# The last gate-and-up unit of 14 experts as an unsplit float32 product from its raw buffer

## The diff under test

In each heavy turn but those of the first three experts and the last, 14 in all, the eighth unit of gate and up is no longer split. TensorE multiplies it from the raw buffer in float32, by a float32 copy of the matching 128 rows of x (`x_last`), which ScalarE makes one turn earlier. ScalarE and VectorE do a tiny instruction in that unit's place, so that their counts stay as they were. The next load into that buffer (the second unit of the light expert) waits for the product of the unit.

```diff
+        x_last = asq
...
-            def load_turn(i, e, e_before):
+            def load_turn(i, e, e_before, after_heavy=False):
                 for k in range(KT):
+                    if k == 1 and after_heavy:
+                        sp.wait_ge(unit_used, 12 * i + (MAIN - 12 + 8))
                     gate_up_unit(e, k, k + 8, 12 * i + (MAIN + k - RAWS + 1))
...
-            with sp.Fori(0, (E - 4) // 2) as p:
+            load_turn(3, expert_at(3), expert_at(2))
+            load_turn(4, expert_at(4), expert_at(3))
+            with sp.Fori(1, (E - 4) // 2) as p:
                 before, now = expert_at(2 * p + 2), expert_at(2 * p + 3)
-                load_turn(2 * p + 3, now, before)
+                load_turn(2 * p + 3, now, before, True)
                 load_turn(2 * p + 4, expert_at(2 * p + 4), now)
-            load_turn(E - 1, expert_at(E - 1), expert_at(E - 2))
+            load_turn(E - 1, expert_at(E - 1), expert_at(E - 2), True)
...
+            g.memset(x_last[:, CAP:], 0.0).then_inc(pads_zeroed, 1)
...
+            def x_part_last(i1):
+                act.wait_ge(x_turned, i1)
+                s.activation(x_last[:, 0:CAP], ps[:, 7, 3 * P:3 * P + CAP], ACT.Copy)
...  ScalarE, light turn
                 gate(i + 1, SLOTS_L)
+                if not last:
+                    x_part_last(i + 2)
                 x_part(i + 2)
...  ScalarE, heavy turn
-                    hi_unit(i, j)
+                    if j == 7:
+                        s.activation(newton[:, 1, 0:1], mhalf[:, :], ACT.Copy).then_inc(hi_done, 1)
+                    else:
+                        hi_unit(i, j)
...  VectorE, heavy turn
-                    lo_unit(i, j)
+                    if j == 7:
+                        v_.memset(newton[:, 0, 0:1], 0.0).then_inc(lo_done, 1)
+                    else:
+                        lo_unit(i, j)
...  TensorE, gate_up
+                    if k == KT - 1 and last_landed is not None:
+                        pe.wait_ge(raw_landed[15 % RAWS], last_landed)
+                        for n in range(4):
+                            mm = t_.matmul(ps[:, n, :], x_last[:, :], raws[15 % RAWS][:, n * 512:(n + 1) * 512],
+                                           start=False, stop=True)
+                        mm.then_inc(unit_used, 1)
+                        break
...  TensorE, heavy turn
-                gate_up(i + 1, 12 * i + (MAIN + 1), i + 0, lambda: turn_a(i + 0, i + 1))
+                gate_up(i + 1, 12 * i + (MAIN + 1), i + 0, lambda: turn_a(i + 0, i + 1),
+                        last_landed=32 * i + (moe_landed(15) - 32))
```

More of the change, by code:

```diff
@@ L2255, in down_light, with gate_up @@
                     mm.then_inc(unit_used, 1)
-            def gate_up(i1, first_lo, free=None, halfway=None, third=False, at_slot=2):
+            def gate_up(i1, first_lo, free=None, halfway=None, third=False, at_slot=2, last_landed=None):
                 pe.wait_ge(sel_gu_ready, i1)
@@ L2310, in _ @@
             turn_x(1)
-            pe.wait_ge(pads_zeroed, 8)
+            pe.wait_ge(pads_zeroed, 9)
             gate_up(1, U + 1, halfway=lambda: turn_x(2), third=True, at_slot=0)
```

## The computation

```python
def expert_block(args):
    xb, e = args
    gu = xb @ w_gu[e] + b_gu[e]              # (rows, 1024) @ (1024, 2048)
    x_glu = jnp.minimum(gu[:, :D_FF], SWIGLU_LIMIT)
    x_lin = jnp.clip(gu[:, D_FF:], -SWIGLU_LIMIT, SWIGLU_LIMIT)
    act = x_glu * jax.nn.sigmoid(SWIGLU_ALPHA * x_glu) * (x_lin + 1)
    return act @ w_down[e] + b_down[e]       # (rows, 1024) @ (1024, 1024)
```

## Where the time went without the edit

| what | value |
|---|---|
| time, median of 3 runs | 1763.04 us (1760.1 to 1766.2) |
| profiled execution: span | 1760.9 us |
| TensorE (PE) busy | 1655.7 us, 94% of the span |
| VectorE (DVE) busy | 1342.4 us, 76% |
| ScalarE (ACT) busy | 1123.2 us, 64% |
| DMA, mean over the span | 280 GB/s, of 493.11 MB |
| DMA, slices of the expert stage | 392 to 403 GB/s, nearly all of them |
| `wlo` in the experts (L1549) | 380 of them, 2284 ns each |
| `whi` in the experts (L1114) | 380 of them, 1913 ns each |

### Its profile

One profiled execution on the slowest core, in us unless ns is written; L12 is line 12 of the kernel. 1 busy time (PEld: TensorE's weight loads), 2 busy tenths in 40 slices (PEclk: granted clock), 3 DMA queues, 4 the chain that ended last, 5 costly groups with the idle time before them and its releaser, 6 DMA issues.

```text
span 1760.9 us, 22457 instructions
## 1 busy us (share of the span) xinstructions
PE 1655.7 (94%) x7739; PEld 1302.7 (74%) x7739; DVE 1342.4 (76%) x1184; ACT 1123.2 (64%) x1030; POOL 652.0 (37%) x480
## 2 busy tenths in 40 slices
PE   7999999999989898999999999999999999999993
PEld 5877767889866576877777777777777777777772
DVE  5444563426343569999999999999999999999992
ACT  4135565234323245777887887888878888888882
POOL 5002221000000025436455455456456456456542
PEclk9999999999999998999999999999999999999996
DMA  9321121424441138999999999999999999999993
GB/s 319 103 92 65 61 82 60 151 78 146 161 122 48 60 128 286 392 387 398 396 399 402 399 400 400 402 402 399 401 400 399 403 395 400 403 398 394 400 368 105
DMA packets 93730, 493.11 MB, mean 280 GB/s; under 512 B 10461, under 2 KB 10530, under 8 KB 44426
## 3 DMA queue, kind: packets, MB, share of 16 engines
q1 hardware_dynamic: 82368, 459.30, 65.8%
q0 software_dynamic: 9824, 28.05, 6.1%
q10 hardware_dynamic: 1482, 5.01, 0.7%
HBM read 476.44 MB, written 20.38 MB: 282 GB/s over the span
## 4 chain that ended last, share of the span: by engine, by line
PE 45%; DVE 26%; issue 15%; ACT 6%; DMA 5%; POOL 0%; DVEq 0%; SPq 0%; ACTq 0%; POOLq 0%
DVE wlo L1549 18%; PE ps L1826 7%; PE ps L1828 7%; PE ps L1827 7%; PE ps L2225 5%; ACT whi L1114 4%; DMA raw<-in_w_down 4%; PE ps L2303 3%; PE ps L2279 2%; DVE glu L1589 2%; PE ps L1949 2%; PE ps L1951 2%; PE ps L1953 2%; DVE lin L1591 1%; PE ps L1976 1%
## 5 line engine op out<-in xcount | busy, mean ns | idle before, releaser
L1549 DVE TENSOR_TENSOR wlo<-raw,whi 128x2048 fp32r<-128x2048 f32 x380 | 847.2, 2284 | 31.1 <-ACT whi L1114 30.4
L1114 ACT ACTIVATE whi<-raw 128x2048 fp32r<-128x2048 f32 x380 | 716.0, 1913 | 96.1 <-DMA raw<-in_w_gu 56.2
L700 POOL TENSOR_TENSOR mark<-ident 1x1 f32<-1x1 f32 x32 | 158.2, 4945 | 344.6 <-ACT ybuf L1156 223.4
L1275 DVE TENSOR_TENSOR wlo<-raw,whi 128x2048 fp32r<-128x2048 f32 x52 | 119.4, 2319 | 147.4 <-ACT whi L846 147.4
L701 POOL DMA_INDIRECT moe_rows<-ybuf,ycur x32 | 205.2, 6413 | 6.7 <-issue 6.7
L2279 PE MATMUL ps<-whi,xhi 128*128 128x512 f32 x544 | 151.7, 401 | 11.1 <-DVE xlo L1554 11.1
L2279 PE MATMUL ps<-wlo,xhi 128*128 128x512 f32 x544 | 146.6, 391 | 0.0
L2279 PE MATMUL ps<-whi,xlo 128*128 128x512 f32 x544 | 146.5, 391 | 0.0
L846 ACT ACTIVATE whi<-raw 128x2048 fp32r<-128x2048 f32 x52 | 98.1, 1917 | 72.2 <-DVE branch L1426 30.2
L2225 PE MATMUL ps<-whi,xhl 128*128 128x512 f32 x480 | 132.3, 397 | 9.7 <-DVE xhl L1559 9.4
L2279 PEld LDWEIGHTS ps<-whi,xhi 128*128 128x128 f32 x544 | 100.8, 190 | 38.8 <-issue 17.4
(11 more groups left out here) (383 smaller groups left out, 3060.3 us busy)
## 6 DMA issues: line engine op xcount, KB each, us to landing
raw<-in_w_gu SPq DMA_DIRECT2D x256, 1024.0 KB, 9.8
raw<-in_w_down SPq DMA_DIRECT2D x128, 1024.0 KB, 8.3
raw<-in_w_in SPq DMA_DIRECT2D x14, 1024.0 KB, 9.9
raw<-in_w_gate SPq DMA_DIRECT2D x8, 1024.0 KB, 5.0
raw<-in_w_xkv SPq DMA_DIRECT2D x8, 1024.0 KB, 5.0
raw<-in_w_attn_up SPq DMA_DIRECT2D x4, 1024.0 KB, 4.9
raw<-in_w_out SPq DMA_DIRECT2D x4, 1024.0 KB, 5.6
raw<-in_w_xq SPq DMA_DIRECT2D x4, 1024.0 KB, 6.8
```

The source lines that it names most:

```text
L700: g.tensor_tensor(mark[:, 0:1], ident[0:1, 0:1], ident[0:1, 1:2], ALU.add)
L1114: s.activation(his[m % DEPTH], raws[m % RAWS], ACT.Copy).then_inc(hi_done, 1)
L1275: v_.tensor_tensor(wlo[:, u % RING, :], raw[:, u % RING, :], whi[:, u % RING, :].bitcast(F32), ALU.subtract).then_inc(lo_done, 1)
L1549: v_.tensor_tensor(los[m % DEPTH], raws[m % RAWS], his[m % DEPTH].bitcast(F32), ALU.subtract).then_inc(lo_done, 1)
```

## On the chip

The edit cost 3.4% of the run time.

The kernel with the change takes 1824.09 us (median of 4 runs, 1820.73 to 1824.57), against 1763.42 us before: 60.7 us more, a ratio of 1.0335 with a 95% interval of 1.0317 to 1.0353.

A forecast was written before the change was run, and what follows sets the result against it. The prediction took the expert stage as nearly full: weight loads at about 400 GB/s, TensorE busy almost throughout. A 2.4 us later light product plus 0.2 for copying x was summed as 14 x 2.5 = 35 us, so 1798 us, range 1765 to 1825.

The forecast's parts named there:

- the load that waits for the product: Light expert's unit 1 load, formerly started at about 1273.6 us after the subtraction, now starts at about 1280.2.
- the DMA queue would run empty: Before the held load: its predecessor landed at about 1280.0 us, the held load starts only at about 1280.2.
- TensorE had no slack for what came behind it: At the light product, beginning 2.4 us later: TensorE cannot give that back, and the queue loses as much.
- the held load landing 5.0 us after its issue: Light expert's unit 1 load, meeting an empty queue, lands at 1285.2 us instead of 1282.5.
- 1285.2 us and 1.9 and 2.3: Held load's landing, then copy and subtraction of that unit, bringing VectorE to 1289.6 us where it finished at 1287.3.
- the 2.4 us of delay: Light product, behind VectorE's late finish, the gate and the light x: begins 2.4 us later than 1291.6.
- the 0.2 for the copy of x: Extra small copy of x adds about 0.2 us in front of the heavy product.
- eight float32 products of 512 columns took 3.60 us, 0.45 each, so four take 1.8 us: Heavy turn's unsplit unit: four float32 matmuls take 1.8 us, replacing twelve split ones of about 2.7 us.
- 0.9 us from TensorE in each heavy turn: Unsplit unit in 14 heavy turns: 1.8 us of matmuls instead of about 2.7, so 0.9 us less TensorE.
- the 35 us forecast: Total loss over the 14 heavy turns, 2.5 us each, giving 1798 us.
- The strongest other way: Lone load lands in 2.6 us at 400 GB/s, TensorE's 0.9 us gained 14 times: about 1750 us; faster 0.10.

## Afterwards

### Why the prediction had the direction and the cause, and too small a sum

**The cause was named rightly: the load that waits for the product.** The prediction said that the next load into the buffer, which used to start when VectorE was done with the unit, would start when TensorE was done, seven microseconds later; that the DMA queue would run empty; and that TensorE had no slack for what came behind it. The runs show the first two steps in the traces and the third in the time. The loads stood nearly still for 3.5 us in one pair of turns (one heavy and one light expert; 18 GB/s, where 422 were moved before) and for 2.5 us in the next. With that wait alone put into the kernel before, and nothing else of the change, it took 1821.8 us against 1763.6: 58.2 us. With the wait taken away and the unsplit product kept (from ScalarE's copy of the unit), it took 1766.5 us. The main cause of the 60.7 us is this wait.

**Its size was nearly right.** The prediction had the held load landing 5.0 us after its issue, taken from loads in the dense stage; it took 4.7 to 4.9 in thirteen of the fourteen pairs, 6.1 in the other. It had the time from the heavy product's end to the light product grow by 3.3 us (the light product 2.4 us later, the heavy one 0.9 us earlier). It grew by 2.98 us (10.76 to 13.74), 42 us in 14 pairs. The prediction's own steps do not add up exactly: 1285.2 us and 1.9 and 2.3 make 1289.4 and not 1289.6, and the 2.4 us of delay with the 0.2 for the copy of x make 2.6 and not 2.5, so its terms stand for 32 to 36 us.

**The step that failed: "eight float32 products of 512 columns took 3.60 us, 0.45 each, so four take 1.8 us".** The eight in that row of the cross-attention were records, not products. In the code of that line four matmuls are issued where the profile counts eight; one float32 matmul leaves two records of 0.45 us. In the kernel after, the four unsplit matmuls are eight records again and take 3.59 us. The Trainium skill's page "FP8 and Floating Point Precision", section "TensorE Precision Notes", says that a true float32 product makes four passes through the array; the trace agrees, with 0.90 us for one product of 512 columns where a fast one starts every 0.23 us. So the change did not take 0.9 us from TensorE in each heavy turn, as forecast; the heavy product grew by 0.81 us (22.62 to 23.43). With half the columns of that product left out, so that it took 1.89 us, close to the 1.8 which the prediction had assumed, the kernel took 1798.8 us: 25.3 us less, and that is nearly all of the difference between the 35 us forecast and the 60.7 us measured. The agreement with the forecast 1798 us is in part luck, because smaller terms cancel in it: the part from the light product to the next heavy one was 0.53 us longer a pair, which the prediction did not count, while the wait cost 0.3 us less than forecast and the 0.2 us for the copy of x did not show. That 1824.09 us still lies inside the stated range, by 0.9 us, is luck as well.

**A term that was missing: the clock.** TensorE idled 2.66 us, did 1.04 us of bias products, idled 0.92 us more, and then ran the light product at a granted clock of 0.53, for 3.5 us or more; the prediction had no such term. The Trainium skill's page "TensorE: Matmul & The Clock Gate", section "HAM oscillation — how this bites in real kernels", describes the like for waits on loads: the wait lets the clock fall, and the cost is paid again at each group. The trace agrees: 0.50 to 0.54 behind the gap in all 14 pairs of the change, and 1.00 in eleven of them when 2.3 us of added bias products filled the gap. Filling it took 20.5 us off (1803.6 us against 1824.1), with the wait as long as ever. So about a third of the change's cost, and perhaps more, since three pairs kept the slow start, reaches the end through the clock, as a consequence of the wait.

**A small gain that the prediction did not count.** With the gap filled, and so nearly always at full clock, the part from the light product to the next heavy one is 31.1 us in the change, where it was 32.2 before; with the wait away it is 31.4. Most of the difference is one wait of TensorE. Between 1000 and 1700 us of the kernel before it idled ten times, 0.83 us each, for VectorE's low part of x ahead of the heavy product; in the change this wait is gone, and with the loads no longer held it is left once. The line of the kernel before, and the one of the kernel with the wait away (us in total, times, longest):

```profile
PE ps L2279 <- DVE xlo L1554: 8.3, 10, 0.9
...
PE ps L2303 <- DVE xlo L1567: 0.2, 1, 0.2
```

What took it away was not tried by itself; the subtraction that VectorE no longer makes is the likely reason, and the longer product, which gives VectorE more time, another. Together: 2.98 for the wait, 0.81 for the product and 0.57 for the light part (1.66 for the clock less 1.09) make 4.36 us a pair, 14 times that 61.0 us, against 60.7 measured.

**The strongest other way did not come about.** The lone load would have had to land in 2.6 us; it took 4.7. The 0.2 us for the extra copy of x does not show: in the kernel with the wait away, which has it too, the light part is shorter than before.

### What to carry to other kernels

A buffer that is read by a later engine comes free later: before letting TensorE read a load buffer directly, compare the moment when it is done with the moment when the earlier reader was, and compare the difference with the transfers still in flight. Here that moment came 7 us later, the load behind it in the same queue stopped everything, and saving 2.3 us of VectorE and 1.9 us of ScalarE in each heavy turn bought nothing. Even with the wait away, the subtraction still saved and the longer product in place, the kernel took 1766.5 us against 1763.6 before: the DMA engines were full there (share 1.01, 398 GB/s), as they were before (1.01, 400), which suggests that a saving elsewhere had little to gain. A count of records in a profile isn't a count of products: set one row against the loop that issues it before dividing.

### What the runs showed of the hardware

One float32 matmul of 512 columns leaves two records and takes 0.90 us at full clock, so it costs about as much as four of the fast ones (0.23 us each); splitting into three fast products was the cheaper way on TensorE, by 0.8 us a unit.

An added 2.3 us of TensorE work in a gap of 2.7 us made the kernel 20.5 us faster: the granted clock behind the gap was then 1.00 in eleven of fourteen pairs, where it had been 0.50 to 0.54 in all.

A load of 1 MB issued into a DMA queue that had run empty landed in 4.7 to 4.9 us (thirteen of fourteen times); with the queue full it took 8.8 us at the same place.
